# The requests for the compression weights go ahead of a wait and of two element-wise stores

## What was changed

The loads of `pe_rows` and `cmp_w2` are issued ahead of the wait for `z_used`; the two loads of `cmp_w1` stay behind it, but come ahead of the two stores of `conv_p`. Nothing else differs, and no wait is dropped.

```diff
             sp.wait_ge(v_ready, TILES)
             store(gmlp_v_s[0].rearrange("b t h d -> (b t) (h d)"), uv[0:NS, NT, GW:2 * GW])
+            for c in range(2):
+                sp.dma_start(pe_rows[:, c * DH:(c + 1) * DH], nsa_cmp_pe[0, c]).then_inc(cmp_w_in, 16)
+                sp.dma_start(cmp_w2[:, c, :], nsa_cmp_w2[0, c]).then_inc(cmp_w_in, 16)
             sp.wait_ge(z_used, 12)
+            for c in range(2):
+                sp.dma_start(cmp_w1[:, c], nsa_cmp_w1[0, c].rearrange("(l p) n -> p l n", p=2 * DH)
+                             ).then_inc(cmp_w_in, 16)
             for f in range(2):
                 fs = slice(f * P, f * P + P)
                 store_slow(conv_p[0, 0, :, fs].rearrange("j p -> p j"), z_p[:, f, SEQ:SEQ + 2], conv_p_stored)
-
-
-            for c in range(2):
-                sp.dma_start(cmp_w1[:, c], nsa_cmp_w1[0, c].rearrange("(l p) n -> p l n", p=2 * DH)
-                             ).then_inc(cmp_w_in, 16)
-                sp.dma_start(pe_rows[:, c * DH:(c + 1) * DH], nsa_cmp_pe[0, c]).then_inc(cmp_w_in, 16)
-                sp.dma_start(cmp_w2[:, c, :], nsa_cmp_w2[0, c]).then_inc(cmp_w_in, 16)
             sp.wait_ge(rows_cleared, 1)
             sp.wait_ge(sh_parts, 6)
```

## The computation

```python
def nsa_compress(rows, pe, w1, w2):            # for keys (c=0) and values (c=1)
    ...
    blocks = (rows[:, idx] + pe).reshape(bsz, n_cmp, CMP_LEN * d)
    return jax.nn.gelu(blocks @ w1) @ w2       # w1: 2048 x 128, w2: 128 x 64, pe: 32 x 64, all f32

def short_conv(z, past, w):                    # z = d_c * d_h, width 256
    zp = jnp.concatenate([past.astype(z.dtype), z], axis=1)
    t = z.shape[1]
    y = sum(w[j] * zp[:, j:j + t] for j in range(CONV_W))
    return y, zp[:, -(CONV_W - 1):]            # the state: the last two rows, 2 x 256
```

## The kernel as it stood

| | |
|---|---|
| time, median of 3 runs | 1174.53 us (1173.57 to 1176.55) |
| the profiled execution's own time | 1175.32 us |
| its span in the profile | 1172.9 us |
| TensorE (PE) busy | 1092.5 us, 93% of the span |
| share of PE in the chain that ended last | 68% |
| share of DMA in that chain | 11% |
| granted TensorE clock, mean over the span | 0.955 of full speed |

### Its profile

The page is one execution under the profiler, slowest core; times in us unless marked ns, Lnnn a source line. Parts: engine busy times, 40 slices in busy tenths (PEclk is TensorE's granted clock), DMA queues, the critical chain, the costliest instruction groups (busy, mean ns, idle before and its releaser), DMA issues.

```text
span 1172.9 us, 15021 instructions
## 1 busy us (share of the span) xinstructions
PE 1092.5 (93%) x4720; PEld 588.9 (50%) x4721; DVE 492.7 (42%) x1021; ACT 414.5 (35%) x770; POOL 134.2 (11%) x201
## 2 busy tenths in 40 slices
PE   8999999999999969999999899995789999999991
PEld 6646755444566624446455544443634444444440
DVE  3111343345764531441335223236503656565664
ACT  0101332445432225453332111112023565655653
POOL 4100000000000010000000000000012434333332
PEclk9999999999999979999999799997589999999996
DMA  8312342432310041115703732214175689887732
GB/s 255 94 37 85 132 144 72 147 118 87 92 52 21 3 86 45 34 48 10 207 15 91 261 124 96 72 63 159 51 256 195 222 292 388 288 294 267 295 105 79
DMA packets 120299, 157.91 MB, mean 135 GB/s; under 512 B 30618, under 2 KB 93402, under 8 KB 120218
## 3 DMA queue, kind: packets, MB, share of 16 engines
q1 hardware_dynamic: 92778, 103.98, 28.6%
q10 hardware_dynamic: 16416, 30.17, 7.1%
q0 software_dynamic: 11056, 23.10, 5.7%
HBM read 139.47 MB, written 52.73 MB: 164 GB/s over the span
## 4 chain that ended last, share of the span: by engine, by line
PE 68%; DMA 11%; DVE 7%; issue 6%; ACT 4%; SPq 1%; POOL 1%; ACTq 1%; POOLq 0%; DVEq 0%
PE psum_all L1465 19%; PE psum_all L1988 10%; PE psum_all L1581 7%; PE psum_all L1536 5%; DMA arena<-slot_rows,partner_now 4%; DMA arena<-x_scratch,tok_now 4%; PE psum_all L1612 3%; PE psum_all L1646 3%; PE psum_all L2080 3%; PE psum_all L1670 2%; PE psum_all L1789 1%; PE psum_all L1638 1%; PE psum_all L1609 1%; DVE arena L2804 1%; DVE arena L2781 1%
## 5 line engine op out<-in xcount | busy, mean ns | idle before, releaser
L1465 PE MATMUL psum_all<-arena 128*128 128x512 f32 (+7 forms) x800 | 231.4, 460 | 0.4 <-DMA arena<-in_w_in 0.4
L2080 PE MATMUL psum_all<-arena 128*128 x400 | 181.1, 607 | 2.7 <-issue 1.7
L1465 PEld LDWEIGHTS psum_all<-arena 128*128 128x128 f32 (+1 forms) x800 | 128.5, 179 | 89.7 <-issue 63.2
L2080 PEld LDWEIGHTS psum_all<-arena 128*128 128x128 f32 x400 | 75.9, 195 | 90.5 <-issue 90.3
L1988 PE MATMUL psum_all<-arena 128*128 128x512 f32 (+1 forms) x288 | 119.7, 598 | 0.0
L1121 ACT ACTIVATE psum_all<-psum_all,neg_max 128x128 f32<-128x128 f32 (+7 forms) x96 | 65.7, 684 | 104.9 <-DVE neg_max L2212 104.6
L1581 PE MATMUL psum_all<-arena 128*128 128x384 f32 (+1 forms) x288 | 92.5, 474 | 0.0
L2068 PE MATMUL psum_all<-arena 128*128 x200 | 90.3, 594 | 1.1 <-ACT arena L1410 1.1
L1988 PEld LDWEIGHTS psum_all<-arena 128*128 128x128 f32 (+1 forms) x288 | 50.7, 186 | 62.5 <-issue 62.4
L1581 PEld LDWEIGHTS psum_all<-arena 128*128 128x128 f32 x288 | 53.2, 190 | 35.9 <-issue 6.5
L2212 DVE TENSOR_REDUCE neg_max<-psum_all 128x1 f32<-128x128 f32 (+7 forms) x96 | 65.0, 719 | 1.6
(11 more groups left out here) (417 smaller groups left out, 1472.9 us busy)
## 6 DMA issues: line engine op xcount, KB each, us to landing
slot_rows<-slot_rows ACTq DMA_DIRECT2D x8, 2048.0 KB, 8.6
arena<-in_w_exp_gate SPq DMA_DIRECT2D x16, 1024.0 KB, 9.0
arena<-in_w_exp_up SPq DMA_DIRECT2D x16, 1024.0 KB, 11.7
arena<-in_w_exp_down SPq DMA_DIRECT2D x16, 1024.0 KB, 14.7
slot_rows<-arena ACTq DMA_DIRECT2D x24, 512.0 KB
arena<-in_x_prompt SPq DMA_DIRECT2D x16, 512.0 KB, 4.2
arena<-in_w_in SPq DMA_DIRECT2D x2, 2048.0 KB, 11.2
arena<-in_cache_nsa_kv SPq DMA_DIRECT2D x64, 64.0 KB, 1.8
```

The lines of the kernel that those rows point to most:

```text
L1465: ins = nc.tensor.matmul(row_bank(j)[p0:p0 + n, 0:cn], xT[:, k, tok0(t):tok0(t) + n], wv[:, k, c0:c0 + cn], start=(k == 0), stop=(k == KD ...
L2080: ins = nc.tensor.matmul(psum[0][:], xT_slot[:, k, :], arena[:, bass.ds(w_at + k * 2 * F, 2 * F)], start=(k == 0), stop=(k == KD - 1))
```

## A guess before measuring

SyncE and the DMA queue were taken to bound the kernel around 414 to 432 us; 9.5 to 10.5 us removed, less a new 1.5 us page wait, gave about 8.5 us net: 1166.0 us, range 1162.5 to 1170.5 us.

## On the chip

Change in run time: -0.87%.

| | before | after |
|---|---|---|
| time, median | 1175.37 us (1173.57 to 1176.55, 4 runs) | 1165.63 us (1162.77 to 1165.89, 4 runs) |
| ratio to before | | 0.9913, 95% interval 0.9892 to 0.9934 |
| the profiled execution's own time | 1175.32 us | 1165.55 us |
| its span | 1172.9 us | 1163.8 us |

The kernel became 0.9% faster, 9.7 us by the medians and 9.1 us by the spans of the two traces.

A forecast was written before the change was run, and what follows sets the result against it.

The forecast's parts named there:

- the chain ran through SyncE and the DMA queue: From the convolution's end at 413.9 us: pe_rows takes 8.65 us to issue, the last cmp_w2 load lands at 432.3 us.
- 7 to 8 us of idle time: TensorE's wait from about 424.3 us, removed because cmp_w1, issued first, lands near 424 us.
- 2.8 us of slow running: Time TensorE loses over the 7 us after its idle time; most of it was to be removed.
- the queue's low rate while they drained: Queue moves only 39 to 107 GB/s while the element-wise stores drain; then cmp_w1 runs at 280 GB/s.
- What moved back: Stores land near 432 us in place of 424; the 32 page requests slide some 8 us to 484, landing near 486.
- a new wait of TensorE for these pages: TensorE, now needing the pages at about 484 us, not 493.95, would wait 0 to 3 us, taken as 1.5.
- requests follow TensorE: Behind the page wait, requests follow TensorE, so the rest of the gain should arrive at the end: about 8.5 us net.
- the predicted net of 8.5 us: Gain expected at the kernel's end, after the new page wait taken as 1.5 us.
- The way to the other side: Stores drain far more slowly behind cmp_w1, pages come at about 500 us, a 16 us wait swallows the gain: 1180 us.

## Looking back

### Why the prediction was right

**What bounded the kernel there.** The prediction said that from the end of the convolution the chain ran through SyncE and the DMA queue, and that TensorE idled 8.05 us and then ran slowly for a while. That was right (the granted clock was 0.57 of full speed in the 8 us behind the idle time), and the main cause of the measured gain is the order of the two element-wise stores and the loads on SyncE's queue. With the two stores alone moved behind the loads the kernel took 1165.9 us (0.9936 of before), as much as with the whole change (1165.63 us, 0.9913; the intervals overlap). With the small loads alone requested early it took 1174.45 us, ratio 0.9995 (0.9983 to 1.0006): no gain clear of the noise.

**What was removed.** Predicted were 9.5 to 10.5 us at TensorE: 7 to 8 us of idle time, because the loads would run at 280 GB/s and land near 424 us, and most of 2.8 us of slow running. Measured were 11.0 us: 8.08 us by the earlier start and 2.92 us by the clock. The loads ran at 298 GB/s from 416 to 422 us, and the margin is thin: the second load of cmp_w1 landed at 423.7 us, and TensorE came for it at 424.26 us.

**Why the stores cost so much.** The prediction read it from the queue's low rate while they drained, and the runs bear it out. With 512 elements of 4 bytes ahead of them the reads of the first matrix moved at 82 GB/s from 417 to 425 us; with 64 elements in the same place, 278 GB/s, and the kernel, which then leaves the rest of the convolution's state unwritten, took 1168.43 us in place of 1175.41 us. The request for pe_rows, 8.65 us long on SyncE, was a consequence and not the cause: with the small requests out of the way, the second load of cmp_w1 was held up in their place (11.01 us for the two requests). What inside the DMA engines makes a read wait for earlier element writes isn't shown by any run here. The Trainium skill (DMA: Bandwidth & Descriptors, "Specifications") says that transfers below 512 bytes are done as a read-modify-write; no run here shows that step itself.

**What moved back, and the step that failed.** The prediction expected the stores to land near 432 us, the 32 pages of nsa_cmp, which are requested behind them, near 486 us, and a new wait of TensorE for these pages of 0 to 3 us, taken as 1.5 us. That step was wrong in its place. Behind cmp_w1 the stores released GpSimd's clearing at 429.1 us, 4.8 us later than before and not 8; the 32 page requests ended at 478.3 us, and TensorE took the pages at 482.93 us without a wait. The loss came 180 us later. There the prediction said that requests follow TensorE, and so that the rest would arrive at the end. They did follow until 603 us, where SyncE began its next page loads 11.0 us earlier than before. But these took 44.3 us in place of 42.6 us, and w_out, the weights of the output projection, is requested behind them and needed 15.0 us: it landed 8.7 us earlier than before, while TensorE was ready 13.1 us earlier and so waited 4.1 us. Before, it had arrived within 0.4 us of the landing. Of the 11.0 us, 7.9 us were left behind the first part of the output projection, and 9.1 us at the end; the 1.2 us between these two no run explains. With the request for w_out moved ahead of the last 16 page loads that wait was gone and the kernel took 1160.94 us, 4.7 us less. The wait isn't fixed, though: in the trace of the kernel with the stores alone moved, w_out landed just as TensorE came. So it is luck that the predicted net of 8.5 us (10 less 1.5) came so close to the measured 9.1 us of the traces: the loss that was put at the pages wasn't there, another of twice its size came at w_out, and a part of that came back later for reasons unknown.

**The way to the other side** was that the stores would drain far more slowly behind cmp_w1 and the pages come at about 500 us. They did not: with nothing behind them on the queue they were done at 429.1 us, some 5 us after the loads, and the page requests behind them ended at 478.3 us.

### What to carry to other kernels

Where loads that an engine will wait for share a queue with stores of scattered single elements, issue the loads first and the stores behind them, as far as the buffers allow; count the elements of a store, and not its bytes alone: here 2 KB in 512 elements held up the loads behind them, and 64 KB in 64 packets did not. A request that takes long on SyncE points to what stands ahead of it on the queue: look there before moving the request itself. And when a stage gets earlier, look for loads further on that landed just in time: a wait of zero with a landing less than 0.4 us ahead, as here for `w_out`, can become the next limit.

### What the runs showed of the hardware that had not been expected

Two stores of 1 KB each, in 512 elements of 4 bytes, had their packets out within 2 us (544 packets from 414 to 416 us) and yet held the reads behind them at 27 to 139 GB/s, counted per us, from 418 to 425 us, with the engines booked for 76% of the time from 417 to 425 us. With the stores behind the loads their packets go out from 422 to 424 us, the queue is then empty, and GpSimd, which waits for their landing, is still released only at 429.1 us: some 5 us pass between the last of the packets and the landing. So most of the time of such a store is spent after its packets, where the packet rows don't show it. And it grows with the number of elements: from issue to landing the stores of 256 elements took 7.8 to 9.9 us before the change, and stores of 32 elements in the same place 1.3 to 1.8 us.
